# A hybrid attention and feed-forward layer: rotary copies behind the first exponentials, latents summed on GpSimd before they are turned, and a re-ordered end

**Profiler page.** How to read it: one execution, slowest core, us unless ns; L and a number is a source line. 1 busy time by engine, 2 the same in 40 slices (tenths; PEclk the granted TensorE clock), 3 DMA queues, 4 the chain that set the end, 5 groups by cost and what they waited for, 6 DMA issues and landing times.

```text
span 684.3 us, 10670 instructions; the slowest of 8 cores (681.3 to 684.3 us)
## 1 busy us (share of the span) xinstructions
PE 658.7 (96%) x4102; PEld 574.8 (84%) x4102; DVE 474.3 (69%) x854; ACT 319.2 (47%) x519; POOL 96.7 (14%) x73
## 2 busy tenths in 40 slices
PE   4989999999999999899999999999999999999995
PEld 4979998989999898688888867668799999999994
DVE  5569887759576685588888787769665555555544
ACT  5656544445343463553443244433556444444443
POOL 1225322313323105230000011000000000000001
PEclk9999999999999999899999999999999999999998
DMA  7984453432533419455454041102557555565521
GB/s 202 249 236 118 107 117 99 104 89 72 111 105 76 121 41 173 117 128 123 95 119 100 1 153 62 63 0 96 181 158 242 186 185 185 185 185 185 185 93 61
DMA packets 71090, 87.35 MB, mean 128 GB/s; under 512 B 37240, under 2 KB 55608, under 8 KB 70392
## 3 DMA queue, kind: packets, MB, share of 16 engines
q1 hardware_dynamic: 71041, 86.68, 46.1%
HBM read 72.90 MB, written 13.80 MB: 127 GB/s over the span
## 4 chain that ended last, share of the span: by engine, by line
PE 87%; DVE 6%; DMA 3%; ACT 2%; issue 0%; SPq 0%; DVEq 0%; ACTq 0%
PE psum L237 32%; PE psum L1985 29%; PE psum L1645 5%; PE psum L1659 5%; PE psum L1370 4%; PE psum L1298 2%; DMA p_raw_rest<-w_kv 2%; PE psum L1343 2%; PE psum L1345 2%; PE psum L1290 2%; PE psum L1299 2%; PE psum L740 1%; PE psum L735 1%; DMA k_work_raw<-x_own_t 1%; DVE f_part_max L1209 1%; DVE p_steps L1214 1%
## 5 line engine op out<-in xcount | busy, mean ns | idle before, releaser
L237 PE MATMUL psum<-k_work_hi,p_wk_hi 128*128 128x256 f32 (+1 forms) x384 | 111.1, 289 | 2.4 <-DVE p_wk_lo L521 2.4
L237 PE MATMUL psum<-k_work_hi,p_wk_lo 128*128 128x256 f32 (+1 forms) x384 | 108.1, 282 | 0.0
L237 PE MATMUL psum<-k_work_lo,p_wk_hi 128*128 128x256 f32 (+1 forms) x384 | 107.8, 281 | 0.0
L1869 DVE TENSOR_TENSOR c_w_lo<-k_w_raw,c_w_hi 128x1024 fp32r<-128x1024 f32 x48 | 58.5, 1222 | 31.5 <-ACT c_w_hi L1784 31.5
L237 PEld LDWEIGHTS psum<-k_work_hi,p_wk_hi 128*128 128x128 f32 (+1 forms) x384 | 69.7, 182 | 4.4 <-DVE p_wk_lo L521 3.8
L237 PEld LDWEIGHTS psum<-k_work_lo,p_wk_hi 128*128 128x128 f32 (+1 forms) x384 | 69.6, 181 | 0.6
L237 PEld LDWEIGHTS psum<-k_work_hi,p_wk_lo 128*128 128x128 f32 (+1 forms) x384 | 69.6, 181 | 0.0
L237 PE MATMUL psum<-k_value_hi,k_work_hi 128*128 128x512 f32 x128 | 51.4, 402 | 0.0
L1985 PE MATMUL psum<-k_work_hi,c_w_hi 128*128 128x256 f32 x176 | 50.1, 284 | 0.5 <-DVE k_work_lo L1874 0.5
L237 PE MATMUL psum<-k_value_hi,k_work_lo 128*128 128x512 f32 x128 | 50.5, 395 | 0.0
L1784 ACT ACTIVATE c_w_hi<-k_w_raw 128x1024 fp32r<-128x1024 f32 x48 | 49.1, 1048 | 2.1 <-DVE k_work_raw L1578 1.1
(11 more groups left out here) (265 smaller groups left out, 1829.2 us busy)
## 6 DMA issues: line engine op xcount, KB each, us to landing
k_w_raw<-w_ff SPq DMA_DIRECT2D x64, 512.0 KB, 4.5
k_work_raw<-x_t SPq DMA_DIRECT2D x32, 256.0 KB, 4.0
feat<-k_latt SPq DMA_DIRECT2D x32, 256.0 KB, 4.2
v_dram<-p_raw_rest SPq DMA_DIRECT2D x16, 256.0 KB, 3.8
k_w_raw<-w_o SPq DMA_DIRECT2D x8, 512.0 KB, 5.3
p_raw_rest<-w_kv SPq DMA_DIRECT2D x5, 612.0 KB, 6.5
p_wk_hi<-feat SPq DMA_DIRECT2D x4, 512.0 KB
p_wk_lo<-feat SPq DMA_DIRECT2D x4, 512.0 KB, 6.3
```

What stands on the lines that cost most here:

```text
L237: op = nc.tensor.matmul(out, w[i], a[j], start=start and k == 0, stop=stop and k == 2, skip_group_check=shared)
L1869: nc.vector.tensor_tensor(w_lo[i % RING], raw[:, i % RAW, :], w_hi[i % RING].bitcast(F32), ALU.subtract).then_inc(w_ready, 1)
```

**Starting point.**

| | us |
|---|---|
| three runs | 686.34, 687.54, 703.56; median 687.54 |
| the profiled execution's own time | 686.26 |
| its span on the slowest core (core 7) | 684.3 |
| spans of the eight cores | 681.3 to 684.3 |
| TensorE busy, of this span | 658.7 |
| VectorE busy | 474.3 |
| ScalarE busy | 319.2 |
| GpSimd busy | 96.7 |

**Task.**

```python
def layer(x):
    h = rmsnorm(x, g_mix)
    p = h @ w_in                       # fq, fk, fv, f_logit, q_lat, kv_lat, k_rope_raw
    # group A, forgetting attention, 8 heads of 64
    logcum = cumsum(log_sigmoid(f_logit + b_f))
    o_fox = softmax(fq @ fk.T / 8 + logcum_q - logcum_k, causal) @ fv
    # group B, latent attention, 8 heads
    q = rmsnorm(q_lat, g_q) @ w_q_up   # 64 plain and 32 rotary columns a head
    ckv = rmsnorm(kv_lat, g_kv) @ w_kv_up
    o_mla = softmax([q_plain, rope(q_rot)] @ [k_nope, rope(k_rope)].T / sqrt(96), chunk_causal) @ v_mla
    x = x + concat(o_fox, o_mla) @ w_o
    x = x + relu(rmsnorm(x, g_mlp) @ w_ff1) ** 2 @ w_ff2
    return rmsnorm(x, g_final)
```

**Modification.** At the start of `fox` the two rotary copies of ScalarE move behind the first two exponentials, and VectorE's first mask moves between the two low parts of the absorbed queries. GpSimd adds `lat_lo` to `lat_hi` into `latt`, in four pieces of 512 tokens; it waits for the absorbed queries' low part and for the last stores of keys, which VectorE no longer waits for. TensorE then turns the sums, in place, in only four of the heads (1, 3, 5 and 7), and VectorE copies each back. At the end the parts of block C for the first tokens come two parts earlier, VectorE makes the gain product instead of GpSimd, the instructions of the two token groups are interleaved in another order, and ScalarE issues the stores of the halves that it scales.

```diff
@@ the extra pieces of fox
-            beside[h, 2] += lat_max[3:] + [("lat_turn", h, 0)]
+            beside[h, 2] += lat_max[3:] + [("lat_turn", h // 2, 0)] * (h % 2 == 1)
...
-            beside[h, 2] += [("lat_turn", h, 0)]
+            beside[h, 2] += [("lat_turn", h // 2, 0)]
@@ fox, GpSimd
         nc.gpsimd.memset(v_second[:, :, HD:], 1.0).then_inc(ones_set, 1)
+        pool.wait_ge(abs_ready, 2)
+        for b in range(2):
+            pool.wait_ge(p.k_stored[b], 32 * LAST)
+        for part in range(KT // 4):
+            nc.gpsimd.tensor_tensor(keep["latt"][:, cols(part, 4), :].rearrange("p t c -> p (t c)"),
+                                    lat_hi[:, cols(part, HALF)].bitcast(F32), lat_lo[:, cols(part, HALF)].bitcast(F32),
+                                    ALU.add).then_inc(lat_whole, 1)
@@ fox, ScalarE
         p.values(LAST, 1)
+        for g in range(2):
+            high_absorbed(g)
+        exponentials(0)
+        exponentials(1)
         act.wait_ge(p.rope_added, 4)
         rotary_high(0)
-        for g in range(2):
-            high_absorbed(g)
-        for i in range(2):
-            exponentials(i)
         repeat_keys(1)
@@ fox, VectorE
-                part, low_half = divmod(h, 2)
-                dst, turned = keep["latt"][:, cols(part, 4), :], src.rearrange("p (t c) -> p t c", t=4)
-                if low_half:
-
-                    dve.wait_ge(x_read, INDEX["lat_turn", h - 1, 0] + 1)
-                    op = nc.vector.tensor_tensor(dst, turned, dst, ALU.add)
-                else:
-                    op = nc.vector.tensor_copy(dst, turned)
-                op.then_inc(x_read, 1)
+                nc.vector.tensor_copy(keep["latt"][:, cols(h, 4), :], src.rearrange("p (t c) -> p t c", t=4)
+                                      ).then_inc(x_read, 1)
...
-        for g in range(2):
-            low_absorbed(g)
         for i in range(2):
+            low_absorbed(i)
             mask_scores(i)
         dve.wait_ge(masks_landed[1], 16)
-        for b in range(2):
-            dve.wait_ge(p.k_stored[b], 32 * LAST)
@@ fox, TensorE
-                part, low_half = divmod(h, 2)
+                pe.wait_ge(lat_whole, h + 1)
                 for t in range(4):
-                    src = (lat_hi, lat_lo)[low_half][:, cols(4 * part + t, P)].bitcast(F32)
-                    last = nc.tensor.transpose(out[:, cols(t, P)], src, ident[:, :])
+                    last = nc.tensor.transpose(out[:, cols(t, P)], keep["latt"][:, 4 * h + t, :], ident[:, :])
@@ finish
-    LAST_PARTS = [(A, 0, 0), (A, 0, 1), (B, 0, 0), (B, 0, 1), (A, 1, 0), (B, 1, 0),
-                  (C, 0, 0), (C, 0, 1), (C, 1, 0), (A, 1, 1), (B, 1, 1), (C, 1, 1)]
+    LAST_PARTS = [(A, 0, 0), (A, 0, 1), (B, 0, 0), (B, 0, 1), (C, 0, 0), (C, 0, 1),
+                  (A, 1, 0), (B, 1, 0), (C, 1, 0), (A, 1, 1), (B, 1, 1), (C, 1, 1)]
@@ finish, ScalarE: the bodies of the three steps are those of before, but for
+            act.wait_ge(act_scaled, t + 1)
+            act.dma_start(out[cols(t, P), cols(1, HALF)], x2[:, t, cols(1, HALF)]).then_inc(act_stored, 16)
+        for half in range(2):
+            final_square(0, half)
+        first_guess(0)
+        final_square(1, 0)
+        scale_second(0)
+        final_square(1, 1)
+        first_guess(1)
+        scale_second(1)
@@ finish, VectorE
+        def gain_second(t):
+            dve.wait_ge(final_in, 2 * t + 2)
+            nc.vector.tensor_tensor(x_own[:, t, cols(1, HALF)], x2[:, t, cols(1, HALF)], last_gain[:, cols(1, HALF)],
+                                    ALU.mult).then_inc(gained, 1)
...
-        add_last(0)
+        add_last(0, 0)
+        add_last(0, 1)
+        gain_second(0)
         last_variance(0)
-        add_last(1)
+        add_last(1, 0)
         last_inverse(0)
+        scale_last(0)
+        add_last(1, 1)
+        gain_second(1)
         last_variance(1)
-        scale_last(0)
         last_inverse(1)
         scale_last(1)
```

More of the change, by code:

```diff
@@ L1770, in _ @@
         for t in range(TT):
-            for half, done in ((0, scaled), (1, act_scaled)):
-                sp.wait_ge(done, t + 1)
-                sp.dma_start(out[cols(t, P), cols(half, HALF)], x2[:, t, cols(half, HALF)]).then_inc(stored, 16)
-        sp.wait_ge(stored, 16 * TT * 2)
+            sp.wait_ge(scaled, t + 1)
+            sp.dma_start(out[cols(t, P), cols(0, HALF)], x2[:, t, cols(0, HALF)]).then_inc(stored, 16)
+        sp.wait_ge(stored, 16 * TT)
+        sp.wait_ge(act_stored, 16 * TT)
     @block.scalar
```

37 lines of the change are left out of this document (15 added, 22 removed).

**Effect.** Change in run time: -0.89%.

The changed kernel takes 680.6 us (median of 680.03, 680.28, 680.92 and 695.47). In some executions cores of one die run at a lower clock and take some per cent longer, as in that of 695.47; such executions are left out of all ratios, and of the times given for the experiments. The ratio to the kernel before is 0.9911, 95% interval 0.9886 to 0.9936: faster, but by less than the two per cent that the prediction set for a change that can be told from none. The profiled execution took 680.28 us, 5.98 less than that of before. This is the page of after, to be read against the earlier trace rows: TensorE is busy for 4.3 us less, with 16 matmuls fewer.

What follows compares the result with a forecast made beforehand. TensorE, busy 658.7 of 684.3 us, was taken as the bound, so savings must shorten its work, idle stretches or half-clock time. 2.0 + 2.0 + 2.8 + 0.9 = 7.7 off 686.26 gave 678.6 us; range 676.0 to 683.0.

Steps and rivals of the forecast that it cites:

- the clock falls anyway: Rival, start of the forgetting attention: the granted clock still falls, as a pause of about 0.5 us stays; 680.6 us, chance 0.19.
- First exponential, 2.0: Start of the forgetting attention: the first exponential starts at 279.5 instead of 281.52, the third score group 2.0 us sooner.
- Clock, 2.0: Third score group to the next head's transposes: with TensorE's pauses shrunk, 6.0 us instead of 8.08; bounds 0 and 3.2.
- I take it that the clock then stays at its upper level: Assumption behind the 2.0 us for the clock, once TensorE's pauses shrink to about none and 0.5 us.
- Turns, 2.8: Heads 0, 2, 4 and 6 each lose four transposes and one read of latents: 2.8 us together, between 1.8 and 3.4.
- I take 0.75: Gain per removed turn in heads 0, 2 and 4: VectorE's copy of 0.61 us and a hand-over; head 6 got 0.5.
- a like round of 0.86: Four transposes and one read for the latent row, priced from turns 13.55 and 14.41 us apart; upper value for a turn.
- GpSimd's sums, nothing: Forgetting attention: four additions, 1.20 to 1.26 us each, cost nothing, neither delaying later work nor locking VectorE's reads of PSUM.
- The slower rival: GpSimd's sums come too late for ScalarE's turned queries in head 1; kernel slower than 686.26 us, chance 0.02.
- slack of 3.4 us a part: Time each of GpSimd's four sums may take from 280.6 before ScalarE waits for the first query copy in head 1.
- The end, 0.9: Tail: last scale 0.7 us sooner after the last matmul, plus 0.2 from stores side by side; bounds 0.3 and 1.1.
- The second store queue: End of the kernel: two stores issued side by side from SyncE and ScalarE save at most 0.4 us, 0.2 taken.

**Why the prediction was right or wrong.**

The time, 680.6, lies in the range, 2 us over the forecast and on the number of the rival "the clock falls anyway". That rival did come true, on four of eight cores, but the exact agreement is chance: the turns gave 1.88 less than forecast, and two terms that are not in the sum, explained below, gave 1.83.

*First exponential, 2.0: right, 2.06.* Counted from core 7's first absorbed head, the exponential started at 279.47, where 279.5 was said, and the third group 1.07 behind it. The mask was on the path as much as the copies. The copies ended at 283.5 and nobody waited for them.

*Clock, 2.0: failed on the core that counts.* The step "I take it that the clock then stays at its upper level" held on four cores, which took 6.01 to 6.03 for the 6.0 forecast. On core 1, the slowest, the clock fell for 6.8 us: 0.06 instead of 2.0, and 0.6 more behind the turned maxima. The prediction had the right pause (0.5 said, 0.71 measured) but asked whether it lets the clock fall, with one answer for all cores. The runs show a chance for each core, 12 in 56 with this pause, and in each of the seven profiles at least one core fell. The metric is the slowest of eight cores, so the rival deserved far more than 0.19. That TensorE's pauses at this place are the cause is shown by filling them (0 in 32); that the 0.71 us alone are, without the 0.26 behind them, is not.

*Turns, 2.8: the term was mis-sized; 1.53 measured.* It failed at "I take 0.75", the vector engine's 0.61 and a hand-over, supported by a like round of 0.86. VectorE's reads had no pause in the three rows shown, but it does pause a few us to either side, as ahead of this mask of the same head, in the kernel before:

```profile
294.62 0.43 DVE L1255 TENSOR_TENSOR psum<-psum,k_fox_mask 128x256 f32<-128x256 f32 x1 [0.51 <-PE psum L1345]
```

Its read was worth up to 0.31, not 0.61; that such pauses absorb the rest is the likely reason, which no run isolates. TensorE's part, 0.38 to 0.39, was the larger and set the price, even under the lower bound of 0.44, in head 6 as in the others. The round of 0.86 stands in another place, between rows of maxima, and was no measure of a turn.

*GpSimd's sums, nothing: right.* They took 4.98 us, no read of PSUM beside them was longer than 0.69, and ScalarE did not wait for GpSimd. The Trainium skill, SBUF — State Buffer, section "Who interferes with whom", was used to tell the sums from the gain product; the traces agree: a vector step with two SBUF inputs is held up to the end of GpSimd's product (0.49 and 1.26 us instead of 0.16), and reads of PSUM beside its sums are not (0.69).

*The slower rival.* Its mechanism is real. By the prediction 5.4 us a part would use up the gain of 7.7; at 5.3 us a part the heads lost 5.7 to 8.6 us. Its slack of 3.4 us a part gives a wait of 4 x 1.9 = 7.6, and ScalarE stood 7.78. But the prediction counted only this wait: it reached TensorE as 5.99, and the rest of the 7.9 on that core came while the clock was down behind it.

*The end, 0.9: 0.98 in sum, 1.04 and -0.06 in its parts.* The tail gained 1.04, not 0.7. The last addition started 0.04 behind the last matmul instead of 0.23, so VectorE was done with the first tokens. That hangs on the new order of parts (without it the tail takes 1.16 more), and 0.33 hangs on the step that GpSimd's product holds up. The two don't add up: the old order with the product on VectorE takes 4.25, more than the 4.13 of before. The second store queue gave 0.1 at most of the 0.2. The Trainium skill, DMA: Bandwidth & Descriptors, section "Issuing engines are not separate DMA queues", says that issuing from several engines saves only the time that the issue itself takes; the traces agree, and the 0.1 is less than one issue (0.33 to 0.43 us).

*Not in the prediction:* 1.47 us, because the profiled slowest core of before had a fall of the clock ahead of the feed-forward part, and 0.36, because its work came to this stage later. Neither belongs to the change.

So, for the two profiled executions: said 2.0 + 2.0 + 2.8 + 0.9 = 7.7; measured 2.06 + 0.06 + 0.92 + 0.98 = 4.02 by the change on the slowest cores, and 1.83 from the other two.

**What to carry to other kernels.**

Where the slowest of several cores is the metric, price a clock that may fall by the chance that any core falls, not by what one core does; a pause of TensorE that can't be removed can be filled with matmuls that nobody reads, and that kernel (0.989 and about 0.987 of the time before, against 0.991 and 0.992) was the fastest here, by a small margin. A stretch of rows without a pause doesn't make an engine the bound: look for its next pause, and where two engines are asked at the same time, take the larger share, not the sum. At an end that several engines share, the order in which the sums become complete can be worth more than moving an instruction.

**What was not expected of the hardware.**

Pauses of TensorE of only 0.71 and 0.26 us went with a fall of the clock on 12 of 56 cores, always 2.4 to 2.7 us behind the third group's start, when TensorE was busy again. On two of the chips the records also hold stretches of mostly 4 to 17 us at 0.81, between the two levels, in pairs of cores at nearly the same time. They stand at some 19, 65 and 262 us on every core, where TensorE is busy nearly throughout, and on many cores also near 485 and 508 us, where they lengthen the way from the output projection to the last matmul from 210.4 to up to 213.6 us. Here is core 0 with the first pause filled; its neighbour core 1 entered 0.2 us later. On those chips the kernel before takes some 4 to 5 us longer than on the others, so each kernel is compared with the kernel before on the same chip.

```profile
264.00:276.00 12.00, 12.00 (x48) 10.03 (x47) 3.99 (x6) 3.77 (x5) 6.72 (x5) 0.81 1.06 218
```
